# A two-layer decoder: where TensorE does the down-projection inside the expert sweeps

## The diff under test

In step p PE now does: the up-projection of pair p, the row transposes of pair p+1, the down-projection of pair p-1, the product transposes of pair p. The last down-projection stands behind the loop. ACT and DVE copy the down-projection's result out in the same new order. POOL and SP are as before.

```diff
         def moe_tensor(l):
             te_xtrans(l, 0, 0, True)
 
-            def one(p, n, turn, first=False, last=False):
-                j, slot = n % 2, n % SLOTS
-                te_up(l, p, j, slot, turn, first)
+            def one(i, n, first=False, last=False):
+                p, j = 6 * i + n, n % 2
+                te_up(l, p, j, n % SLOTS, 2 * i + n // SLOTS, first)
                 if not last:
                     te_xtrans(l, p + 1, (j + 1) % 2, False)
+                if not (first and n == 0):
+                    down(i, n - 1, first)
                 te_hidden(l, p, j, first and n == 0)
-                te_down(l, p, j, slot, turn, first and n == 0)
+
+            def down(i, n, first=False):
+                te_down(l, 6 * i + n, n % 2, n % SLOTS, 2 * i + n // SLOTS, first)
...
+            down(0, NPAIR - 1)
 
         def moe_scalar(l):
...
                     gate(p, j, first)
                     if not (last and j == 1):
                         xt(p + 1, (j + 1) % 2, first and j == 0)
-                    yout(p, j, first)
...
+                    if not (first and j == 0):
+                        yout(p - 1, (j + 1) % 2, first or (second and j == 0))
...
+            yout(NPAIR - 1, 1, False)
 
         def moe_vector(l):
...
                     gated(p, j)
                     if not (last and j == 1):
                         xt(p + 1, (j + 1) % 2, first and j == 0)
+                    if not (first and j == 0):
+                        yout(p - 1, (j + 1) % 2, first or (second and j == 0))
                     hidden(p, j, first)
-                    yout(p, j, first)
...
+            yout(NPAIR - 1, 1, False)
```

More of the change, by code:

```diff
@@ L1298, in moe_tensor @@
             te_xtrans(l, 0, 0, True)
-            def one(p, n, turn, first=False, last=False):
-                j, slot = n % 2, n % SLOTS
-                te_up(l, p, j, slot, turn, first)
+            def one(i, n, first=False, last=False):
+                p, j = 6 * i + n, n % 2
+                te_up(l, p, j, n % SLOTS, 2 * i + n // SLOTS, first)
                 if not last:
                     te_xtrans(l, p + 1, (j + 1) % 2, False)
+                if not (first and n == 0):
+                    down(i, n - 1, first)
                 te_hidden(l, p, j, first and n == 0)
-                te_down(l, p, j, slot, turn, first and n == 0)
+            def down(i, n, first=False):
+                te_down(l, 6 * i + n, n % 2, n % SLOTS, 2 * i + n // SLOTS, first)
             for n in range(2):
-                one(n, n, 0, first=True)
+                one(0, n, first=True)
             with TE.Fori(0, 4) as i:
                 for n in range(2, 8):
-                    one(6 * i + n, n, 2 * i + n // SLOTS)
+                    one(i, n)
             for n in range(NPAIR - 6, NPAIR):
-                one(n, n, n // SLOTS, last=n == NPAIR - 1)
+                one(0, n, last=n == NPAIR - 1)
+            down(0, NPAIR - 1)
         def moe_scalar(l):
@@ L1336, in moe_scalar, with two @@
             xt(0, 0, True)
-            def two(i, first, last):
+            def two(i, first=False, last=False, second=False):
                 for j in range(2):
@@ L1343, in two @@
                         xt(p + 1, (j + 1) % 2, first and j == 0)
-                    yout(p, j, first)
[L1345 to L1348, removed]
+                    if not (first and j == 0):
+                        yout(p - 1, (j + 1) % 2, first or (second and j == 0))
+            two(0, True)
+            two(1, second=True)
+            with S.Fori(2, NPAIR // 2 - 1) as i:
+                two(i)
+            two(NPAIR // 2 - 1, last=True)
+            yout(NPAIR - 1, 1, False)
         def moe_gpsimd(l):
@@ L1398, in two @@
                         xt(p + 1, (j + 1) % 2, first and j == 0)
+                    if not (first and j == 0):
+                        yout(p - 1, (j + 1) % 2, first or (second and j == 0))
                     hidden(p, j, first)
-                    yout(p, j, first)
[L1401 to L1404, removed]
+            two(0, True)
+            two(1, second=True)
+            with V.Fori(2, NPAIR // 2 - 1) as i:
+                two(i)
+            two(NPAIR // 2 - 1, last=True)
+            yout(NPAIR - 1, 1, False)
         def up_weights_load(b, w, e, s):
```

## The program it belongs to

```python
D_MODEL, SEQ, N_EXPERTS, TOP_K, D_EXPERT = 1024, 512, 64, 2, 256

for layer in range(2):
    x = x + mixer(rms_norm(x, ...))        # layer 0: S5 and RG-LRU; layer 1: latent attention
    x = x + hierarchical_moe(rms_norm(x, ffn_norm[layer]), ...)

def hierarchical_moe(h, w_group, b_group, w_expert, b_expert, w1, w3, w2):
    # top-1 group of 8, then top-2 experts in it, 512 tokens -> 1024 assignments over 64 experts
    ...
    def expert_block(args):
        xb, e = args
        return (jax.nn.silu(xb @ w1[e]) * (xb @ w3[e])) @ w2[e]     # all float32
    ...
    out = jnp.zeros((n_tok, dm), h.dtype).at[tok_sorted].add(g_sorted[:, None] * y_disp[dest])
```

## Where the time went without the edit

| what | value |
|---|---|
| time, median of 3 | 1800.18 us (1798.22 to 1801.88) |
| the profiled execution: time, span | 1798.09 us, 1796.2 us |
| PE busy | 1405.1 us, 78% of the span |
| DMA share, 550 to 650 us and 1400 to 1500 us | 1.02 and 1.01 (402 and 401 GB/s) |
| down-projection of pair 0 ends, layer 0 and 1 | 408.47 us, 1279.02 us |
| down-projection of pair 31 ends, layer 0 and 1 | 897.47 us, 1767.51 us |
| granted PE clock, 385 to 395, 395 to 401, 401 to 404 us | 0.50, 0.75, 1.00 |
| the same sweep, 650 to 750 us | 0.93 |

### Its profile

How to read it: one execution, slowest core, us unless ns; L and a number is a source line. 1 busy time by engine, 2 the same in 40 slices (tenths; PEclk the granted TensorE clock), 3 DMA queues, 4 the chain that set the end, 5 groups by cost and what they waited for, 6 DMA issues and landing times.

```text
span 1796.2 us, 18735 instructions
## 1 busy us (share of the span) xinstructions
PE 1405.1 (78%) x5548; PEld 615.6 (34%) x5548; DVE 577.4 (32%) x1063; ACT 305.9 (17%) x594; POOL 384.0 (21%) x484
## 2 busy tenths in 40 slices
PE   5966879849878877777838969994897887887883
PEld 3421213523323323332325437544333322332331
DVE  5979991251111111111140665315111111111112
ACT  3671001101110001001023343211111001100100
POOL 2006881012322222222100000000222222222120
PEclk9986989969999999999968989996899989998997
DMA  7102003269999999999732020307699999999994
GB/s 215 47 8 86 1 0 152 95 253 391 390 403 403 406 400 399 407 411 389 309 105 100 0 106 1 153 35 281 255 396 400 395 402 398 402 412 396 393 366 179
DMA packets 81971, 464.27 MB, mean 258 GB/s; under 512 B 13504, under 2 KB 15584, under 8 KB 32384
## 3 DMA queue, kind: packets, MB, share of 16 engines
q1 hardware_dynamic: 68352, 435.81, 61.6%
q0 software_dynamic: 11840, 21.52, 3.8%
q10 hardware_dynamic: 1728, 6.29, 0.9%
HBM read 453.14 MB, written 18.94 MB: 263 GB/s over the span
## 4 chain that ended last, share of the span: by engine, by line
PE 37%; SPq 28%; DVE 18%; DMA 6%; issue 6%; ACT 3%; POOL 1%; POOLq 0%; DVEq 0%; ACTq 0%
SPq L1410 18%; PE ps L1272 12%; SPq L1415 10%; PE ps L1292 5%; DMA ring<-in_moe_w 3%; PE ps L398 3%; PE ps L1262 2%; PE ps L777 2%; DVE ring L637 2%; PE ps L387 2%; PE ps L209 1%; DMA region_a<-ytok 1%; PE ps L830 1%; DVE extra L484 1%; PE ps L352 1%
## 5 line engine op out<-in xcount | busy, mean ns | idle before, releaser
L1272 PE MATMUL ps<-ring,region_b 128*64 128x512 f32 x1408 | 347.7, 650 | 79.9 <-issue 53.1
L1376 DVE TENSOR_TENSOR extra<-extra,ps 128x256 f32<-128x256 f32 x64 | 27.0, 421 | 611.9 <-ACT extra L1328 611.9
L1272 PEld LDWEIGHTS ps<-ring,region_b 128*64 128x64 f32 x1408 | 116.9, 150 | 308.0 <-issue 269.8
L1272 PE MATMUL ps<-wbuf,region_b 128*64 128x512 f32 x320 | 159.5, 657 | 44.9 <-DMA region_a<-in_moe_w 28.0
L1292 PE MATMUL ps<-ring,extra 128*64 128x512 f32 x704 | 160.8, 598 | 34.8 <-DVE extra L1382 34.8
L1272 PE MATMUL ps<-region_a,region_b 128*64 128x512 f32 x320 | 159.7, 657 | 0.0
L1216 POOL DMA_INDIRECT region_b<-hrow,icol x128 | 118.6, 926 | 156.2 <-issue 156.2
L1228 POOL DMA_INDIRECT ytok<-extra,icol x128 | 112.2, 876 | 162.8 <-issue 162.8
L1328 ACT ACTIVATE extra<-ps 128x256 f32<-128x256 f32 x64 | 24.6, 384 | 589.0 <-PE ps L1272 589.0
L1389 DVE COPY extra<-ps 128x512 f32<-128x512 f32 x64 | 44.3, 692 | 248.0 <-PE ps L1292 248.0
L1226 POOL COPY icol<-blkidx 64x2 int32 (+1 forms) x64 | 11.2, 176 | 462.9 <-DVE extra L1389 462.9
(11 more groups left out here) (288 smaller groups left out, 1746.6 us busy)
## 6 DMA issues: line engine op xcount, KB each, us to landing
ring<-in_moe_w SPq DMA_DIRECT2D x264, 1024.0 KB, 26.5
wbuf<-in_moe_w SPq DMA_DIRECT2D x80, 1024.0 KB, 26.4
region_a<-in_moe_w SPq DMA_DIRECT2D x40, 1024.0 KB, 28.7
region_a<-ytok SPq DMA_DIRECT2D x16, 512.0 KB, 4.6
wbuf<-in_ev_w_in SPq DMA_DIRECT2D x3, 2048.0 KB, 10.6
hrow<-region_a ACTq DMA_DIRECT2D x8, 512.0 KB, 15.3
wbuf<-in_mla_w_in SPq DMA_DIRECT2D x2, 1408.0 KB, 26.9
wbuf<-in_mla_w_uq SPq DMA_DIRECT2D x1, 2304.0 KB, 8.6
```

The costliest lines, as they stand in the source:

```text
L1272: last = TE.matmul(ps[CAP * g:CAP * (g + 1), 2 + j, :], xtr[j][:, k, CAP * g:CAP * (g + 1)], up_weights(2 * slot + g, k), start=k == 0, st ...
```

## Measured

Run time went up by 22.9%.

The kernel after takes 2211.68 us (median of 6, 2209.18 to 2215.36) against 1798.7 us for the kernel before in the same comparison: ratio 1.229 (95% interval 1.228 to 1.231), 413 us slower. The profiled execution has a span of 2208.4 us, against 1796.2 before. The instructions of PE are the same in number (5548).

The account below looks back on a forecast made before the run. It took a dependency from down-projection through POOL's gather to the next down-projection as the bound: 29 rounds of 22.3 us make 647 us, a sweep 181 us longer, two 363 us; it stated 2145 us, range 2020 to 2250 us.

Parts of the forecast that it names:

- the weight loads bound the sweeps before: Both sweeps before the change: loads set 15.8 us a pair, PE needs some 12.7 us, so saving PE short waits gains nothing.
- The circle and its members: Mid-sweep: each down-projection waits, behind row transposes on PE, for a gather POOL issues only after scattering the previous down-projection's result.
- The length of a round: From one down-projection's end to the next: 20.3 us at full clock, about 22.3 us with slow PE work after idling.
- the landing: From POOL's last gather issue until the gathered rows arrive, in each mid-sweep pair: 6.2 us.
- The clock: After PE idles about 8 us, row transposes take 1.95 us, not 1.16; down-projection gains an estimated 1.2 us on 3.65.
- the circle at full clock: Both sweeps without any slowing of PE's clock: about 243 us more than the kernel before.
- The end of a sweep: The last two pairs of each sweep, which wait for no gather: about 16 us.
- The start: The first down-projection of a sweep comes 7.4 us later, behind the second up-projection.
- The sum: A sweep ends near 415.9 + 647 + 16 = 1079 us, not 897.5: 181 us more, 363 us for two; 2145 us stated.
- The strongest case for no change: Mid-sweep gathers land before the up-projection ends, loads stay the bound: about 1800 us; a result within 0.2% was given 3%.

## Review

### Why the prediction was right, and where it was off

The main cause, shown: the change closed a circle of dependencies in which each down-projection waits for a gather that the down-projection before it has released. POOL gathers the token rows of pair p+3 only after it has scattered the result of pair p, and PE now transposes these rows ahead of the down-projection of pair p+1. One round of this takes 23.1 to 23.2 us, where the weight loads allowed a pair every 15.8 us. The kernel after takes 2211.7 us against 1798.7 us. With the new order on PE kept and only POOL's order turned round, so that the rows of pair p+3 are gathered before pair p is scattered, it took 1809.4 us; with POOL's order kept and the down-projection put just ahead of the row transposes (and the copies of ACT and DVE with it), 1807.7 us.

- That the weight loads bound the sweeps before, so that time saved on PE there is worth nothing: right. The waits before the down-projection went from 51.5 us to 1.4 us in sum without a gain, and in the two runs just named the DMA share between 550 and 650 us is 1.02 again, at a time no better than before.
- The circle and its members: right. PE's idle time before the row transposes is 521 us, all of it ended by gathers. A down-projection has its input copied out soon after the up-projection has begun (at 654.04 us in one round), but it begins only behind the transposes that wait (at 669.84 us), and then at once (1.4 us of idle time in sum). The Trainium skill ("PSUM — Partial Sum Buffer", section "Engine vs sequencer instructions") says that matmuls on TensorE start and complete in program order. The trace agrees.
- The length of a round, from the end of one down-projection to the end of the next: 20.3 us forecast at full clock, made of 1.1 us to POOL's start, 8.2 us to its last gather, 6.2 us until that lands, 1.16 us of transposes and 3.65 us of down-projection. Over the 58 rounds of the two sweeps PE's and POOL's timelines have, on the mean, 1.1 us and 8.1 us for the first two, and 7.0 us from the issue of the last gather to the start of the transposes. So the landing was mis-sized, by 0.8 us. Of that, 0.24 us lie between the landing and the transposes, for which the sum had no term. The rest is the landing itself: the 6.2 us were the median of both gathers of a pair in one stretch of the kernel before, where the second one of a pair, on which the circle runs, took 6.5 to 6.6 us on the mean of a sweep, and it is 6.7 us here (29.2% of the chain of waits between 416 and 1085 us, over 29 rounds). Why it is longer here by the rest was not tested.
- The clock: that the transposes would take 1.95 us in place of 1.16 was right (1.94 us). For the down-projection the forecast added 1.2 us to 3.65. The mean of all 64 is (217.1 + 102.3) / 64 = 4.99 us; six of them lie outside the circle and take 3.6 to 3.65 us, so the 58 on it take 5.1 us, 1.5 us more than at full clock. This term was mis-sized by 0.3 us.
- The clock's share of the loss: with 12.3 us of useless matmuls a pair put into PE's wait, PE never rested, and transposes and down-projections together took 302.9 us against 440.6 us here. By that, an estimate, the clock's share is about 138 us of 413, and the other 275 us are the circle at full clock, for which the forecast says 243 us (its own terms, 58 rounds of 20.3 us in place of 22.3, give about 247). With half of that filler, 6.1 us a pair, the kernel took 2127.4 us: the two steps were 85.9 us shorter and the time 84.3 us (80.2 us between the two profiled executions).
- The windows of the kernel after show how the clock goes with the rest (first column from:to, last three granted PE clock, DMA share, GB/s):

```profile
636.00:646.00 10.00, 1.41 (x8) 0.47 (x5) 0.42 (x1) 0.38 (x1) 1.86 (x2) 0.73 1.01 396
646.00:648.00 2.00, 2.00 (x10) 1.54 (x10) 0.32 (x1) 0.32 (x1) 0.00 (x0) 0.50 0.80 332
648.00:653.00 5.00, 5.00 (x17) 1.33 (x14) 0.38 (x1) 0.28 (x1) 0.00 (x0) 0.71 0.02 7
653.00:656.00 3.00, 3.00 (x16) 1.17 (x17) 1.02 (x2) 0.60 (x1) 0.28 (x2) 1.00 0.50 194
```

PE is nearly without work from 636 to 646 us. The 2 us of transposes behind that have a granted clock of 0.50, which is 1.2 GHz of 2.4, the next 5 us 0.71 on the mean, and then it is 1.00. So a wait on the circle is paid twice, once as a wait and once as slow work behind it, and the two runs with filler bear that out. The Trainium skill ("TensorE: Matmul & The Clock Gate", section "What's actually happening") has the same two states, half rate after idleness and full rate after activity.
- The end of a sweep: 16 us forecast for the last two pairs, 15.7 us measured (1085.91 to 1101.57). The start: 7.4 us later forecast, 7.7 us measured (416.21 against 408.47).
- The sum: with the slow clock a round of 22.3 us was forecast and 23.1 to 23.2 us measured, and 58 rounds times 0.85 us are 49 us, most of it the landing and the down-projection. The terms of the forecast, 363 us on 1800, give 2163 us; the 2145 us stated lie 18 us under that sum, for no reason in the text. Together these are the 67 us that separate it from 2211.7 us. The slip did not help: the terms as they stand come nearer to the measured time.
- Not in the forecast: what the order on PE costs without the circle. With POOL's order turned round in both kernels, the one with the new PE order takes 1809.4 us and the one with the old 1800.5 us, 8.9 us for two sweeps. The trace of the first of these shows two sources in the sweep of layer 0: the DMA engines running dry for 1.8 us near its start, since the first w2 load is released later, and 2.6 us more between the last up-projection and the end. That they are all of it was not tested.

The strongest case for no change, that gathers would land before the up-projection is over, is refuted: behind it PE still waited for them, 252.0 us in 29 pairs of layer 0, 8.7 us on the mean.

### What to carry to other kernels

Before an operation on an in-order engine is moved behind a wait, follow that wait through the other engines' orders to see whether it comes back to the operation moved; count how many pairs the circle spans before and after, and compare its length per pair with the bound of the stage. Here two pairs became one, and 15.8 us a pair became 23.1. Where the new order is to stay, one link is enough to stretch the circle over two pairs again: one pair of neighbours swapped on PE, or on POOL, gave back over 400 us. Where the loads already bound a stage, as here, closing idle gaps of PE gained nothing, and a later release of a buffer left the DMA engines dry for 1.8 us at the start of a sweep.

### What the runs showed of the hardware that I had not expected

- A rest of PE did not by itself tell the clock of the work behind it. In the run with 6.1 us of filler a pair, rests of 2.70 us and 3.70 us before the transposes were followed by down-projections of 5.35 us and 3.65 us: the longer rest by the faster one.

```profile
1024.58 1.13 PE L1262 MATMUL ps<-con,region_b 128*128 128x128 f32 x8 [3.70 <-DMA region_b<-hrow,icol]
1025.64 3.65 PE L1292 MATMUL ps<-ring,extra 128*64 128x512 f32 x16
```

- One float32 matmul call of 128x512 appears as two instructions on PE, 0.43 us from one to the next at full clock: 14 calls are 28 instructions and 12.3 us.
- What a gather's landing depended on was whether the DMA engines were busy at that moment, not their mean share: median 6.2 us before (mean share 1.02), 6.2 to 6.9 us after (0.74). In the kernel after, the DMA engines were busy at 1.01 and 1.02 in the very stretches in which a gather was under way (636 to 646 and 661 to 668 us). The last gather of each sweep met no weight loads (DMA share 0.25 and then 0.07 behind its issue at 1075.53 us in layer 0): the transposes began 2.8 and 3.0 us after its issue in the two sweeps, against 5.5 to 9.8 us in the other 56 rounds. By that, an estimate, some 4 us of a round come from the weight loads in flight beside the gather. No run tested this by itself, and the number of rows in a gather differs from pair to pair.
